# Row maxima of the sample's attention, taken one step ahead

## What was changed

The code that takes a tile's maximum becomes a function. Step 0 calls it for tile 0 ahead of everything else, and each step m calls it for tile m + 1 at its end, behind the reciprocal of tile m - 1 and the taking of the next head's queries. Where the next tile is a head's first, the maxima of the past scores go along. The instructions themselves, and the programs of the other engines, stay as they were.

```diff
+                def maxima(m):
+                    h, j, col = m // STILES, m % STILES, m % 4
+                    a = full(i, ("Sa", m))
+                    dve.tensor_reduce(stat[:, 0, col:col + 1], a[:, :], AX.X, ALU.max, negate=True)
+                    if j == 0:
+                        b = full(i, ("Sb", h))
+                        dve.tensor_reduce(past_max[:, h % 2, :], b[:, :].rearrange("p (j n) -> p j n", j=STILES),
+                                          AX.X, ALU.max, negate=True)
+                    dve.drain()
+                    dve.tensor_tensor(stat[:, 0, col:col + 1], stat[:, 0, col:col + 1], past_max[:, h % 2, j:j + 1],
+                                      ALU.min).then_inc(max_ready.sem, 1)
+
                 for m in range(STEPS):
                     yield PLACE[i, ("step", m)]
                     h, j = m // STILES, m % STILES
                     before = m - 1
+                    if m == 0:
+                        maxima(0)
                     if 0 <= before < PAIRS:
...
                         dve.reciprocal(share, share).then_inc(share_ready.sem, 1)
-                    if m < PAIRS:
-                        col = m % 4
-                        a = full(i, ("Sa", m))
-                        dve.tensor_reduce(stat[:, 0, col:col + 1], a[:, :], AX.X, ALU.max, negate=True)
...
-                        dve.tensor_tensor(stat[:, 0, col:col + 1], stat[:, 0, col:col + 1], past_max[:, h % 2, j:j + 1],
-                                          ALU.min).then_inc(max_ready.sem, 1)
                     if h + 1 < HEADS and j == 1:
                         take_queries(h + 1)
+                    if m + 1 < PAIRS:
+                        maxima(m + 1)
```

## The program it belongs to

```python
def block(args):                      # one block of 128 query rows
    ql, qp = args
    s = (jnp.einsum('bqhc,bkc->bhqk', ql, ckv) + jnp.einsum('bqhr,bkr->bhqk', qp, kpe)).astype(jnp.float32) * scale
    p = jax.nn.softmax(s, axis=-1).astype(ckv.dtype)
    return jnp.einsum('bhqk,bkc->bqhc', p, ckv)
```

## The kernel as it stood

| | before |
|---|---|
| median of 3 runs | 4836.96 us (4836.65 to 4839.69) |
| profiled execution, its own time | 4835.33 us |
| its span | 4833.5 us |
| TensorE matmul busy | 3990.7 us (83%) |
| VectorE busy | 3161.8 us (65%) |
| ScalarE busy | 666.9 us (14%) |
| GpSimd busy | 2558.4 us (53%) |
| mean granted clock of TensorE, share of full speed | 0.93 |

### Its profile

The page is one execution under the profiler, slowest core; times in us unless marked ns, Lnnn a source line. Parts: engine busy times, 40 slices in busy tenths (PEclk is TensorE's granted clock), DMA queues, the critical chain, the costliest instruction groups (busy, mean ns, idle before and its releaser), DMA issues.

```text
span 4833.5 us, 39547 instructions
## 1 busy us (share of the span) xinstructions
PE 3990.7 (83%) x12079; PEld 2060.3 (43%) x12079; DVE 3161.8 (65%) x7479; ACT 666.9 (14%) x1347; POOL 2558.4 (53%) x2570
## 2 busy tenths in 40 slices
PE   8878777859988988888878797886998898777777
PEld 4544336635553433443433343573565443322223
DVE  0248887586656764665568687757765677776763
ACT  1221261100001000110010205301100101000000
POOL 0005455246655655555556655532565666777774
PEclk9888898979999999999999899897999999999999
DMA  8458779679999999999999886885999999999997
GB/s 282 153 179 331 237 240 365 218 273 393 399 377 357 380 392 389 376 368 389 383 368 374 302 335 216 287 299 196 376 399 377 364 386 355 401 408 389 401 408 297
DMA packets 591361, 1621.65 MB, mean 336 GB/s; under 512 B 52064, under 2 KB 218544, under 8 KB 589874
## 3 DMA queue, kind: packets, MB, share of 16 engines
q0 software_dynamic: 368640, 1342.34, 72.9%
q1 hardware_dynamic: 221938, 276.62, 16.6%
q10 hardware_dynamic: 576, 0.16, 0.0%
HBM read 1616.16 MB, written 2.79 MB: 335 GB/s over the span
## 4 chain that ended last, share of the span: by engine, by line
PE 35%; DMA 30%; DVE 17%; POOL 8%; issue 5%; ACT 3%; DVEq 2%; SPq 0%; PEldq 0%; ACTq 0%; POOLq 0%; PEld 0%
DMA rows<-in_peer_u_dram,idx 19%; PE ps L1496 12%; PE ps L1022 10%; POOL rows L2393 7%; DVE rows L2279 6%; DMA ring<-in_w_in_dram 4%; DMA rows<-in_peer_v_dram,idx 3%; PE ps L1029 3%; PE ps L992 2%; DMA ring<-in_w_ada_dram 2%; DVE work L2323 1%; PE ps L1270 1%; POOL work L2393 1%; PE ps L1062 1%; DMA work<-in_peer_v_dram,idx 1%
## 5 line engine op out<-in xcount | busy, mean ns | idle before, releaser
L2393 POOL DMA_INDIRECT rows<-in_peer_u_dram,idx x1280 | 1307.6, 1022 | 1487.7 <-DVE dots L2279 779.6
L2279 DVE CUSTOM_DVE_ANT_0 rows<-rows,ps 128x1024 f32<-128x1024 f32 x1024 | 1247.2, 1219 | 935.4 <-DMA rows<-in_peer_u_dram,idx 924.6
L1496 PE MATMUL ps<-rows,work 128*128 128x512 f32 x2736 | 1312.4, 617 | 257.1 <-DMA rows<-in_peer_v_dram,idx 208.3
L2393 POOL DMA_INDIRECT rows<-in_peer_v_dram,idx x940 | 926.6, 986 | 573.0 <-PE ps L1496 271.9
L1496 PEld LDWEIGHTS ps<-rows,work 128*128 128x128 f32 x2736 | 509.6, 196 | 967.0 <-issue 773.0
L1496 PE MATMUL ps<-work 128*128 128x512 f32 x1360 | 652.6, 611 | 81.0 <-DMA work<-in_peer_v_dram,idx 78.3
L1022 PE MATMUL ps<-h_s,ring 128*128 128x256 f32 (+1 forms) x1792 | 467.2, 421 | 61.3 <-DMA ring<-in_w_in_dram 61.3
L1496 PEld LDWEIGHTS ps<-work 128*128 128x128 f32 x1360 | 249.8, 193 | 423.9 <-issue 362.0
L1022 PEld LDWEIGHTS ps<-h_s,ring 128*128 128x128 f32 x1792 | 348.8, 196 | 184.0 <-issue 76.6
L2393 POOL DMA_INDIRECT work<-in_peer_v_dram,idx x340 | 323.5, 951 | 185.7 <-PE ps L1496 104.9
L2360 DVE TENSOR_SCALAR work<-cst,acts,g_w 128x128 f32<-128x128 f32 x1024 | 365.8, 359 | 34.3 <-PE ps L1496 10.4
(11 more groups left out here) (271 smaller groups left out, 3352.7 us busy)
## 6 DMA issues: line engine op xcount, KB each, us to landing
ring<-in_w_in_dram SPq DMA_DIRECT2D x92, 1024.0 KB, 12.5
ring<-in_w_ada_dram SPq DMA_DIRECT2D x48, 1024.0 KB, 11.3
ring<-in_peer_wq_dram SPq DMA_DIRECT2D x48, 1024.0 KB, 11.6
ring<-in_w_out_dram SPq DMA_DIRECT2D x24, 1024.0 KB, 12.7
rows<-in_peer_u_dram,idx POOLq DMA_INDIRECT x1280, 7.8
rows<-in_peer_v_dram,idx POOLq DMA_INDIRECT x940, 7.7
ring<-in_tables_dram SPq DMA_DIRECT2D x10, 1024.0 KB, 8.0
ring<-in_w_branch_c_dram SPq DMA_DIRECT2D x16, 512.0 KB, 10.4
```

Of the source, the lines that this page charges most:

```text
L1496: mm = pe.matmul(y_acc[:, cols], diag[:, e % TOPK, :], v_row_of(t, e)[:, cols], start=e == 0, stop=e == EXPERTS - 1)
L2279: dve.tensor_tensor_reduce(rows[:, s, :], rows[:, s, :], tok, 1.0, 0.0, ALU.mult, ALU.add, dots[:, e:e + 1]).then_inc(rows_u_free, 1)
L2393: pool.indirect_dma_start(to, None, table, bass.IndirectOffsetOnAxis(ap=idx[:, t % 2, e:e + 1], axis=0)).then_inc(came, 16)
```

## Forecast, written ahead of the run

No engine is full; in attention TensorE, ScalarE and VectorE pass each score tile round a ring. Delays of 1.7 and 0.5 us make 2.2 us a head, 35 us for 16 heads, giving 4871 us, range 4845 to 4893.

## Timing with the edit

The kernel now needs 1.2% more time.

The changed kernel takes 4893.58 us (median of 4 runs, 4886.68 to 4900.71), the kernel before 4836.81 us. The ratio is 1.0122, 95% interval 1.0106 to 1.0138: 57 us slower. The profiled execution took 4886.68 us.

A forecast was written before the change was run, and what follows sets the result against it.

The forecast's parts named there:

- The place of the larger part: At a head's first tile, where VectorE also waits for past scores: 1.7 of the 2.2 us a head.
- The delay at a head's start: Past maximum and expert pair now precede the last tile's reciprocal, so the transposes start 1.7 us later.
- The delay later in the head: After a head's start, early exponential and later reciprocal about cancel; 0.5 us more, as VectorE meets the pair before a reciprocal.
- the sum: Delays at a head's start and later in the head: 2.2 us a head, 35 us for 16 heads.
- the end of the sum: TensorE and ScalarE have no work to fill the delay, expert rows advance one a step: the end moves by 35 us.
- The rival: Early exponentials take away half of TensorE's waits for the scaling in both layers: 30 us, time 4807 us; faster 0.13.

## Review

### Why the prediction had the direction and the cause, and too small a size

The forecast was 4871 us (4845 to 4893), 34 us slower; measured were 4893.58 us, 57 us slower, just outside the range.

The main cause of the 57 us is the order on VectorE. It works in order, and the change puts its wait for the next tile's scores, and the 2.5 us expert pair behind that wait, ahead of the previous tile's reciprocal. ScalarE's scaling waits for that reciprocal, and TensorE's transposes wait for the scaling. With wait and maximum still ahead of the reciprocal, but behind the expert pair, the kernel took 4833.64 us, ratio 1.0001 (0.9991 to 1.0010) to the kernel before: the whole loss was gone.

**The place of the larger part was right.** The prediction put most of the cost at each head's first tile, whose maximum also needs the past scores. With only these tiles taken ahead the kernel lost 47 us, with only the other three of each head 20 us.

**The delay at a head's start was right.** It was given as 1.7 us, as the distance from the past scores to the transposes. Measured from VectorE's start on the past scores, that distance went from 2.95 to 4.77 us in the heads read, 1.8 us more.

**The delay later in the head was about right.** It was given as 0.5 us. Between the transposes of a head's first tile and those of its third lay 6.66 us before and 7.42 after, 0.8 us more. Behind these the head lost another 0.6 us by slower matmuls of the past scores (1.48 for 0.91 us). With the 1.8 us at its start that is the 3.15 us by which the head grew, from 18.88 to 22.03. The order of the work therefore costs 2.4 to 2.6 us in a head read by itself, where 2.2 were forecast. The changed kernel with its TensorE waits filled took 4867.77 us, 32 us over the kernel before, or 2.0 us for each of 16 heads; the sum had said 35 us.

**The step that failed was the end of the sum**, the statement that the end moves by these 35 us: it charged for the longer waits and left TensorE's speed as it was, a term put at nothing without a reason. The granted clock of the two attention stages fell from 0.93 and 0.95 to 0.85 and 0.89, and about as many matmuls took 239.3 us instead of 219.1. The slow ones read from the trace stand behind long waits, on the path, but not every long wait has them: the four matmuls of a head's queries took 3.34 us behind a wait of 3.10 us, and 1.72 us, as before the change, behind one of 2.75 us. A run that put five idle matmuls a head into the waits of the changed kernel, and changed nothing else, was 26 us faster (4867.77 for 4893.58 us) at a clock of 0.95 and 1.00. So of the 57 us some 31 are the order and 26 the clock. The 95% interval of the filled kernel's ratio, 1.0042 to 1.0082, is some 20 us wide and that of the changed kernel some 15, so that split holds to about 12 us. And the filling raised the clock of the second layer's stage above the 0.95 of the kernel before, so the 26 us can hold some gain that the change had not lost. The Trainium skill, "TensorE: Matmul & The Clock Gate", Part 1, says that the default state is throttled and activity releases the throttle; the traces of the changed kernel without and with the idle matmuls agree, with 0.85 against 0.95 in the first layer's stage.

**The rival fell.** It held that early exponentials would take away half of TensorE's waits for the scaling and save 30 us. In the head read the exponentials of the next tile did come early, from 3011.47 to 3012.6 us, but they were not what the transposes waited for: ScalarE then stood idle for 1.71 us until the reciprocal, and began the scaling at 3014.30. In the second layer's stage the wait of the transposes grew from 30.2 to 41.5 us. What can be won there lies in the order of scaling and exponential on ScalarE. With the scaling of a tile ahead of the next tile's exponentials, in the kernel before, the time was 4805.11 us, ratio 0.9926 (0.9909 to 0.9942). At a head's start the reciprocal was there already, and only ScalarE's order held the scaling back. In the changed kernel, where the reciprocal comes late, the same order together with earlier past scores gained nothing (4899.51 us); it was not tried there by itself.

What stays open: why making the past scores earlier costs 17 us when the scaling goes first (4822.08 against 4805.11 us), and whether the two halves of the loss overlap, which add up to 67 us and not to 57, with intervals of some 16 us each. The early wait with the expert pair moved behind the reciprocal was not run either; it would show whether the early exponential is worth anything once nothing stands between the two.

### What to carry to other kernels

Before a wait is moved ahead on an engine that works in order, list what stands behind it now and who waits for each: an early answer for one consumer is a late one for another, here by the 2.5 us of unrelated work in between. In a ring through several engines, ask whether the result that the longest wait names (here the scaled tile) can be made first on its engine. That helps where its input is there already, as in the kernel before (31 us), and not where the input itself is late. When a change lengthens TensorE's waits in a stage that is bound by latency, look up in a trace how long the matmuls on the path take at the lower clock, and give that a term of its own.

### What the runs showed of the hardware that was not expected

TensorE's granted clock fell to its lower level behind waits of little more than 2 us. In a head of the changed kernel, in the second layer, TensorE waited 2.75 us until 3015.28 and then worked with a granted clock of 1.00 until 3031 us. It waited another 2.14 us until 3030.30, and from 3032 to 3034 us the clock was 0.50, the lower of its two levels (1.2 of 2.4 GHz). Behind the next wait, of 3.10 us, it was 0.50 again from 3038 to 3041 us. Other heads had longer waits, up to 5.91 us in the first layer's stage and 3.95 us in the second's, so it is not shown how much of the fall of a whole stage, from 0.95 to 0.89 in the second layer, waits of this length explain.

In slices of 1 us, the granted clock was under 0.95 in 22 of 141 slices of the first layer's stage and 17 of 136 of the second's in the kernel before, and in 63 of 168 and 42 of 155 in the changed one. With idle matmuls in the waits it was 17 of 158 and 2 of 144, and that kernel, with more work, was 26 us faster. The kernel before had waits of 0.92 and 1.39 us in the same places; filling those raised its clock from 0.93 and 0.95 to 0.98 and 0.99 and gave nothing that could be measured (0.9997, 0.9985 to 1.0010), with idle matmuls that took longer than the waits they filled.
